# Stage-one order and the split last chunk in an eight-core transformer block

### Which function is being tuned?

```python
D_MODEL = 1024; BATCH = 4; SEQ = 4096; D_FF = 4096; SGU_LEN = 128; CHUNK = 64
h = rmsnorm(x, norm1_g)
p = h @ w_in                      # q | k | v | f_logit | u | sv | gates
logf = log_sigmoid(f_logit + b_f)
y_a = forgetting_attention(q, k, v, logf) @ w_a     # logits + c[t] - c[s], c = cumsum(logf), causal
# spatial gating: LayerNorm of gelu(sv), then a block-lower-triangular 128x128 mix over positions
y_b = (gelu(u) * (W_s @ layernorm(gelu(sv)) + b_s)) @ w_b
x = x + (sigmoid(g_a) * y_a + sigmoid(g_b) * y_b) @ w_o
h2 = rmsnorm(x, norm2_g)
x = x + square(relu(h2 @ w_up)) @ w_down
return rmsnorm(x, normf_g)
```

### Which lines change?

In stage one GpSimd's loads of wf and of two Wp tiles, and its memset of wsTb, stand after its second product instead of ahead of its first. 20 filling passes are added ahead of the first sv products, and 36 become 48 behind them. The transposes a6 to a11 stand earlier, ahead of some k units, centrings and mixings. In the last chunk, the down product, the sum, the squares, the norm, the output pieces and the stores go in two halves of 256 tokens.

```diff
-w16 x0.0 x0.1 n0 s0 s1 s2 s3 r0 c0 x1.0 x1.1 c1 c2 w36 n1 u0 ...
+w16 x0.0 x0.1 n0 w20 s0 s1 s2 s3 r0 c0 x1.0 x1.1 c1 c2 w48 n1 u0 ...
-... a3 k0 a4 a5 m8 c12 k1 a6 k7 a7 m9 k4 a8 a9 c13 q0 c14 a10 a11 c15 m10 m11 u15 ...
+... a3 k0 a4 a5 m8 k1 a6 a7 k7 a8 a9 c12 m9 a10 a11 k4 c13 q0 c14 c15 m10 m11 u15 ...
@@ tensor
+            def half_norm(h):
+                for kc in range(8):
+                    w.wait_ge(a_sq2, 57 + 8 * h + kc)
+                    ins = e.matmul(pss[:, h * 512:h * 512 + 256], onesb[:], sq2[:, kc * 512 + h * 256:kc * 512 + (h + 1) * 256], start=kc == 0, stop=kc == 7)
+                ins.then_inc(p_nrm2, 1)
+
+            def last_down():
+                w.wait_ge(a_rl, 128)
+                for j in range(16):
+                    h, dc = divmod(j, 8)
+                    w.wait_ge(v_dn, 213 + j)
...
+                    for n in (30, 31):
...
+                        for fc in range(4):
+                            w.wait_ge(g_a, 4 * n + fc + 1)
+                            c0 = fc * 512 + h * 256
+                            ins = e.matmul(pss[:, (4 + j % 4) * 512:(4 + j % 4) * 512 + 256], fdn[e8 % 2][:, fc * 1024 + dc * 128:fc * 1024 + (dc + 1) * 128],
+                                           aT[n % 4][:, c0:c0 + 256], start=fc == 0 and n == 30, stop=fc == 3 and n == 31)
+                    ins.then_inc(p_dn, 1)
+                    if j == 12:
+                        half_norm(0)
+                half_norm(1)
...
-            ffn_down(27)
-            norm2(7)
+            last_down()
@@ scalar
+            def half_rstd(h):
...
+                e.activation(out=tv2[:, h * 256:(h + 1) * 256], in_=pss[:, h * 512:h * 512 + 256], func=AF.Ln, scale=1.0, bias=epsT[:, 0:1]).then_inc(a_ln2, 1)
+                w.wait_ge(a_ln2, 8 + h)
+                e.activation(out=rs3[:, h * 256:(h + 1) * 256], in_=tv2[:, h * 256:(h + 1) * 256], func=AF.Exp, scale=-0.5).then_inc(a_rs2, 1)
...
+            for h in range(2):
+                for kc in range(8):
+                    if h == 1 and kc == 6:
+                        half_rstd(0)
+                    w.wait_ge(v_dn, 217 + 8 * h + kc)
+                    e.activation(out=sq2[:, kc * 512 + h * 256:kc * 512 + (h + 1) * 256], in_=xsl(kc, 3)[:, h * 256:(h + 1) * 256], func=AF.Square,
+                                 scale=1.0 / 32.0).then_inc(a_sq2, 1)
+            half_rstd(1)
@@ vector
+            for j in range(16):
+                h, dc = divmod(j, 8)
+                part = xsl(dc, 3)[:, h * 256:(h + 1) * 256]
+                w.wait_ge(p_dn, 217 + j)
...
+                e.tensor_tensor(part, pss[:, (4 + j % 4) * 512:(4 + j % 4) * 512 + 256], part, ALU.add).then_inc(v_dn, 1)
+                if j % 2:
+                    out_piece(2, j // 2)
+            last_pieces(0)
+            last_pieces(1)
@@ gpsimd, ahead of the first product
-            w.wait_ge(d_x[4], 16)
-            load(wf[:], wf_d[:, :], d_wf)
-            load(Wp[0][0][:], wpair_d[0, 0], d_Wp[0][0])
-            load(Wp[0][1][:], wpair_d[0, 1], d_Wp[0][1])
-            w.wait_ge(d_wsTb, 16)
-            e.memset(wsTb[64:128, :].rearrange("p (g i) -> p g i", i=128)[:, :, 0:64], 0.0).then_inc(g_ws, 1)
-            w.wait_ge(g_ws, 1)
@@ gpsimd, behind the second product
                     if blk == 1:
+                        w.wait_ge(d_x[4], 16)
+                        load(wf[:], wf_d[:, :], d_wf)
+                        load(Wp[0][0][:], wpair_d[0, 0], d_Wp[0][0])
+                        load(Wp[0][1][:], wpair_d[0, 1], d_Wp[0][1])
+                        w.wait_ge(d_wsTb, 16)
+                        w.wait_ge(g_vln, 2)
+                        e.memset(wsTb[64:128, :].rearrange("p (g i) -> p g i", i=128)[:, :, 0:64], 0.0).then_inc(g_ws, 1)
+                        w.wait_ge(g_ws, 1)
                         load(Wp[0][2][:], wpair_d[0, 2], d_Wp[0][2])
```

More of the change, by code:

```diff
@@ L59 @@
 STAGE1 = """
[L60 to L64, removed]
+w16 x0.0 x0.1 n0 w20 s0 s1 s2 s3 r0 c0 x1.0 x1.1 c1 c2 w48 n1 u0 x2.0 u1 x2.1 u2 u3 s4 c3 bias n2 s5 m0 x3.0 s6 x3.1
+f1 s7 u4 n3 m1 x4.0 u5 u6 x4.1 f0 v0 u7 r1 v2 f2 n4 x5.0 m2 x5.1 v3 v1 c4 f3 n5 x6.0 x6.1 c5 m3 q1 k3 v4 n6 s8 m4 u8
+u9 m5 x7.0 x7.1 c6 s9 s10 f4 f6 n7 c7 u10 k6 v5 f5 q4 u11 f7 z s11 u12 cum r2 u13 off v7 c8 c9 s12 s13 m6 u14 a0 c10
+a1 c11 s14 s15 r3 a2 m7 v6 a3 k0 a4 a5 m8 k1 a6 a7 k7 a8 a9 c12 m9 a10 a11 k4 c13 q0 c14 c15 m10 m11 u15 k2 m12 m13 k5
+score q6 m14 m15
 """
@@ L282, in build @@
         tv2 = at("tv2", 512, F32, OFF_B + 2 * KB)
+        rs3 = at("rs3", 512, F32, OFF_B + 6 * KB)
         pss = nc.alloc_psum_tensor("pss", [128, 8 * 512], F32)
@@ L691, in ffn_down @@
                     ins.then_inc(p_dn, 1)
+            def half_norm(h):
[8 more added lines that the diff above has]
+                    w.wait_ge(v_dn, 213 + j)
+                    if j == 3:
+                        w.wait_ge(a_ln2, 7)
+                    for n in (30, 31):
+                        e8 = ups[n][0]
+                        w.wait_ge(d_fdn[e8 % 2], 16 * (e8 // 2 + 1))
+                        for fc in range(4):
[7 more added lines that the diff above has]
+                half_norm(1)
             ffn_up(0)
@@ L856, in rstd2 @@
                 e.activation(out=rs2[:], in_=tv2[:], func=AF.Exp, scale=-0.5).then_inc(a_rs2, 1)
+            def half_rstd(h):
+                w.wait_ge(p_nrm2, 8 + h)
+                w.wait_ge(a_rs2, 7 + h)
+                e.activation(out=tv2[:, h * 256:(h + 1) * 256], in_=pss[:, h * 512:h * 512 + 256], func=AF.Ln, scale=1.0, bias=epsT[:, 0:1]).then_inc(a_ln2, 1)
+                w.wait_ge(a_ln2, 8 + h)
+                e.activation(out=rs3[:, h * 256:(h + 1) * 256], in_=tv2[:, h * 256:(h + 1) * 256], func=AF.Exp, scale=-0.5).then_inc(a_rs2, 1)
             def relus(n):
@@ L877, in _ @@
                 rstd2(3 + I)
-                squares2(4 + I)
-            rstd2(7)
+                if I < 3:
+                    squares2(4 + I)
+            w.wait_ge(p_nrm2, 7)
+            for h in range(2):
[6 more added lines that the diff above has]
+            half_rstd(1)
         @block.vector
@@ L1083, in _, with last_pieces @@
                 h2_piece(3, kc)
-            for d in range(28):
+            def last_pieces(h):
+                for kc in range(8):
+                    w.wait_ge(a_rs2, 8 + h)
+                    w.wait_ge(v_dn, 217 + 8 * h + kc)
+                    w.wait_ge(d_out[kc], 48)
+                    e.scalar_tensor_tensor(out=ostg[kc][:, h * 256:(h + 1) * 256], in0=xsl(kc, 3)[:, h * 256:(h + 1) * 256], scalar=gf(kc),
+                                           in1=rs3[:, h * 256:(h + 1) * 256], op0=ALU.mult, op1=ALU.mult).then_inc(v_o, 1)
+            for d in range(27):
                 I = d % 4
@@ L1094, in _ @@
                     out_piece(d - 25, 7)
-            for kc in range(8):
-                out_piece(3, kc)
+            for j in range(16):
+                h, dc = divmod(j, 8)
+                part = xsl(dc, 3)[:, h * 256:(h + 1) * 256]
+                w.wait_ge(p_dn, 217 + j)
+                w.wait_ge(v_dn, 192)
+                e.tensor_tensor(part, pss[:, (4 + j % 4) * 512:(4 + j % 4) * 512 + 256], part, ALU.add).then_inc(v_dn, 1)
[3 more added lines that the diff above has]
+            last_pieces(1)
         @block.gpsimd
@@ L1295, in _ @@
                 e.dma_start(out=xres[n % 7][:], in_=xown_d[n // 8, :, n % 8 * 512:(n % 8 + 1) * 512]).then_inc(d_xres[n % 7], 16)
-            for n in range(32):
+            for n in range(24):
                 I, kc = divmod(n, 8)
@@ L1299, in _ @@
                 e.dma_start(out=out_d[I, :, kc * 512:(kc + 1) * 512], in_=ostg[kc][:]).then_inc(d_out[kc], 16)
+            for h in range(2):
+                for kc in range(8):
+                    c0 = h * 256
+                    w.wait_ge(v_o, 25 + 8 * h + kc)
+                    e.dma_start(out=out_d[3, :, kc * 512 + c0:kc * 512 + c0 + 256], in_=ostg[kc][:, c0:c0 + 256]).then_inc(d_out[kc], 16)
             for i in range(8):
-                w.wait_ge(d_out[i], 64)
+                w.wait_ge(d_out[i], 80)
     return nc
```

### What did one profiled run look like?

The page is one execution under the profiler, slowest core; times in us unless marked ns, Lnnn a source line. Parts: engine busy times, 40 slices in busy tenths (PEclk is TensorE's granted clock), DMA queues, the critical chain, the costliest instruction groups (busy, mean ns, idle before and its releaser), DMA issues.

```text
span 1163.2 us, 22599 instructions; the slowest of 8 cores (1158.2 to 1163.2 us)
## 1 busy us (share of the span) xinstructions
PE 1115.3 (96%) x8122; PEld 581.0 (50%) x8256; DVE 468.2 (40%) x741; ACT 561.3 (48%) x743; POOL 278.5 (24%) x371
## 2 busy tenths in 40 slices
PE   6799989999999999999999999999999999999996
PEld 2265546666666665544444444444444444444442
DVE  2378653333333322152222466333444443331335
ACT  3688678888888889942222332111111111113332
POOL 1114323021011021052222003333333333333220
PEclk8899999999999999999999999999999999999998
DMA  7956021010010040075000834111111222130113
GB/s 191 219 194 150 2 43 31 2 34 3 1 35 2 2 71 13 2 125 121 1 1 1 191 109 73 37 37 37 37 37 37 37 37 41 33 57 17 73 73 145
DMA packets 19947, 68.35 MB, mean 59 GB/s; under 512 B 3056, under 2 KB 3216, under 8 KB 15632
## 3 DMA queue, kind: packets, MB, share of 16 engines
q0 software_dynamic: 6736, 31.51, 15.5%
q1 hardware_dynamic: 12816, 35.36, 9.6%
q10 hardware_dynamic: 288, 0.03, 0.0%
HBM read 89.27 MB, written 8.98 MB: 84 GB/s over the span
## 4 chain that ended last, share of the span: by engine, by line
PE 86%; DMA 5%; DVE 3%; issue 2%; ACT 2%; POOL 1%; SPq 0%; DVEq 0%; ACTq 0%; POOLq 0%
PE pss L670 19%; PE pss L689 19%; PE pss L461 10%; PE pss L361 6%; PE pss L523 5%; PE pss L654 5%; PE pss L358 4%; PE pss L620 4%; PE pss L615 4%; PE pss L579 2%; PE pss L574 2%; PE pss L547 2%; DMA xbuf<-xprev 2%; DMA xbuf<-xown 1%; PE pss L377 1%
## 5 line engine op out<-in xcount | busy, mean ns | idle before, releaser
L1090 DVE TENSOR_TENSOR x1T<-pss,x1T 128x512 f32<-128x512 f32 x224 | 154.2, 691 | 263.0 <-PE pss L689 244.0
L768 ACT ACTIVATE PT<-pss 128x1024 bf16<-128x1024 f32 x224 | 225.0, 1023 | 37.6 <-PE pss L461 25.6
L689 PE MATMUL pss<-aT,fdn 128*128 128x512 bf16 x1003 | 224.5, 379 | 1.9 <-DVE x1T L1090 0.8
L670 PE MATMUL pss<-h2T,fup 128*128 128x512 bf16 x1003 | 224.5, 379 | 1.1
L862 ACT ACTIVATE rl<-pss 128x512 f32<-128x512 f32 x128 | 76.4, 597 | 306.7 <-PE pss L670 305.2
L1214 POOL TENSOR_TENSOR aT<-rl 128x512 bf16<-128x512 f32 x128 | 133.9, 1046 | 261.1 <-ACT rl L862 261.1
L689 PEld LDWEIGHTS pss<-aT,fdn 128*128 128x128 bf16 x1024 | 100.0, 98 | 121.9 <-issue 1.2
L670 PEld LDWEIGHTS pss<-h2T,fup 128*128 128x128 bf16 x1024 | 100.2, 98 | 120.8
L523 PEld LDWEIGHTS pss<-V,PT 128*128 128x128 bf16 x2176 | 107.2, 97 | 62.8 <-issue 4.2
L523 PE MATMUL pss<-V,PT 128*128 128x65 bf16 x2176 | 118.3, 193 | 2.5 <-POOL PT L1162 1.6
L1162 POOL TENSOR_SCALAR_AFFINE_SELECT PT<-PT 128x128 bf16<-128x128 bf16 x128 | 37.3, 296 | 275.7 <-ACT PT L768 244.5
(11 more groups left out here) (152 smaller groups left out, 1170.8 us busy)
## 6 DMA issues: line engine op xcount, KB each, us to landing
xbuf<-xprev SPq DMA_DIRECT2D x8, 1024.0 KB, 7.4
xres<-xown SPq DMA_DIRECT2D x32, 256.0 KB, 5.2
fup<-w_up POOLq DMA_DIRECT2D x8, 1024.0 KB, 8.6
fdn<-w_down POOLq DMA_DIRECT2D x8, 1024.0 KB, 8.8
out<-ostg SPq DMA_DIRECT2D x32, 256.0 KB, 2.0
xbuf<-xown SPq DMA_DIRECT2D x6, 1024.0 KB, 6.6
Wb<-wmrg POOLq DMA_DIRECT2D x8, 768.0 KB, 13.6
Wp<-wpair POOLq DMA_DIRECT2D x12, 256.0 KB, 5.3
```

The costliest lines, as they stand in the source:

```text
L670: ins = e.matmul(ps(fc), fup[e8 % 2][:, kc * 512 + fc * 128:kc * 512 + (fc + 1) * 128], h2T[:, kc * T + I * 512:kc * T + (I + 1) * 512], s ...
L689: ins = e.matmul(ps(4 + dc % 4), fdn[e8 % 2][:, fc * 1024 + dc * 128:fc * 1024 + (dc + 1) * 128], aT[n % 4][:, fc * 512:(fc + 1) * 512], s ...
L768: e.activation(out=PT[k % 4][:, :], in_=ps(sb, 2), func=AF.Exp, scale=0.125).then_inc(a_e, 1)
L1090: e.tensor_tensor(xsl(dc, I), ps(4 + dc % 4), xsl(dc, I), ALU.add).then_inc(v_dn, 1)
```

### What were the times without the change?

| | us |
|---|---|
| median of 3 runs | 1165.34 |
| lowest run | 1165.23 |
| the profiled execution's own time | 1164.83 |
| its span (slowest core, core 4) | 1163.2 |
| spans of the eight cores | 1158.2 to 1163.2 |
| PE busy | 1115.3 (96%) |
| ACT busy | 561.3 (48%) |
| DVE busy | 468.2 (40%) |
| POOL busy | 278.5 (24%) |

### What was expected?

The prediction took TensorE, 96% busy, to bound the kernel. Its terms, 4.5 + 0.5 + 1 + 2 = 8 us off 1165.3, gave 1157.3 us, 8 times in 10 between 1152.5 and 1163.

### Faster or slower?

Faster: a run takes 0.81% less time than it did.

| | before | after |
|---|---|---|
| median, us (20 runs each) | 1166.04 | 1156.91 |
| lowest run, us | 1163.3 | 1153.43 |
| spans of the eight cores, profiled run, us | 1158.2 to 1163.2 | 1149.8 to 1157.0 |
| median core's span (worked out), us | 1161.25 | 1151.0 |

The ratio of after to before is 0.9919, 95% interval [0.9911, 0.9927]: 8.5 to 10.4 us faster. The forecast was 1157.3 us.

A forecast was written before the change was run, and what follows sets the result against it.

The forecast's parts named there:

- The chain behind GpSimd's wait: Stage one: with GpSimd's products first, ScalarE's chain moves some 6 us ahead; TensorE saves 2.9 + 2.2 = 5.1 us, counted 4.5.
- The filling passes: Stage one: 20 passes ahead let the first products run faster, by 1.2 us at most; counted as 0.5 us.
- The decay transposes: Moved earlier, they remove the first scores' 2.2 us wait for the decay rows' transfer; counted 1 us, as displaced projections are needed.
- The tail: Last chunk in halves: sixteen output pieces of 0.4 us end at 1157.8 instead of 1160.04, 2.2 us less; counted 2.
- The rival: Half-width matmuls expose weight loads, filling delays first products 4 us, chunk transfers eat the gain: 1168 us; no separate chance given.

### Why was the prediction right?

The main cause of the gain is that GpSimd's first two products no longer stand behind its wait for an input chunk. ScalarE's third centring waited 7.28 us for the first of those products, and in its program order the next rstd, the first eviction of a u projection and the next chunk's squares stand behind that centring. With the products ahead of the loads alone, the kernel ran at 0.9943 [0.9926, 0.996] of the time before, 6.6 us less of the 9.4 us that the whole change gave (0.9919 [0.9911, 0.9927]).

- **The chain behind GpSimd's wait: 5.1 us by the rows, counted as 4.5. Right mechanism, sized low.** It measured 6.6 us. The sum took the profiled core's wait for the u eviction (2.9 us) and one slow pass (2.2 us). Left out was the rest of the slow stretch: from 52 to 60 us that core's mean granted clock was 0.57, and the next six norm passes too took 2.54 us, against 1.90 us for seven at full clock with the products first. Timelines of TensorE, core 4, of before and of the run with the products first:

```profile
57.58 2.54 PE L348 MATMUL pss<-sq,onesb 128*128 128x512 bf16 x6 [0.22 <-issue]
```

```profile
54.46 1.90 PE L348 MATMUL pss<-sq,onesb 128*128 128x512 bf16 x7
```

The wait of ScalarE also differed from core to core, 4.1 to 7.9 us in the profiled execution, as the chunk lands at different times; a sum from one core holds for that core. The forecast took 0.6 us off because transfers might become the wait. One did, for 2.66 us on the slowest core, but the part gained more than was counted all the same.
- **The filling passes, matmuls whose result nobody needs: counted as 0.5 us, for faster first products. Missed: alone they gave nothing** (1.0001 [0.9991, 1.0012]). The first products did run faster, 7.07 us for 32 on seven of the eight cores in place of 8.5 to 10.0, which is more than the 1.2 us that the forecast set as the most. But the 20 passes ahead of them made them start 2.2 us later in the median, so they ended no sooner (26.7 us in the median, 26.5 before). With 48 in place of 36 passes behind them the u products took 7.07 us on all cores, where they had taken 7.07 to 9.19, and what that won was given back at ScalarE's wait for GpSimd, up to 10.5 us in that run. Beside the products first they gave no difference that could be measured either (0.9938 against 0.9943).
- **The decay transposes: counted as 1 us. Right**; alone they measured 1.5 us (0.9987 [0.9976, 0.9998], 0.2 to 2.8 us). The 2.2 us wait of the first scores went, and short waits of TensorE for the evictions between the transposes, 1.4 us in all where there had been 0.5, stand in its place.
- **The tail, the last chunk in two halves of 256 tokens: counted as 2 us. This is the step that failed.** Alone the halves measured 1.0 [0.999, 1.001] of the time before; the trace shows 0.6 to 0.7 us from the start of the last down product to the end of the span. The sum forecast where the last output piece would end, 21.9 us behind that start (before: 24.2), and it ended at 22.5. It then took for granted that the stores behind it would take as long as before. They had been 8 issues, one per 0.67 us piece, and 3.2 us from the last piece to the end. Now 16 issues on SyncE take 8.04 us, 0.5 us each, while the 16 pieces take 6.42 us, so the issues fall behind and the end comes 4.2 us behind the last piece. So 0.6 us of the forecast was lost ahead of the stores and 1.0 us in them. With every second store issued by the idle ScalarE the stretch behind the last piece took 2.2 to 2.3 us, and the tail 1.7 to 1.8 us less.
- **The rival, 1168 us, did not come about.** Its first half was that half-width matmuls no longer hide their weight loads: 104 of them took 11.52 us, 111 ns each, half of the 221 ns that 512 columns take (32 in 7.07 us). The Trainium skill, "TensorE: Matmul & The Clock Gate", section "Back-to-back issue gap", gives N/2.4 + 2.5 ns at full clock for an isolated matmul, by which 256 columns would take an estimated 109 ns, and about 131 ns for 512 columns in a stream of weight loads and matmuls. This stream's 111 and 221 ns agree with the first and not with the second; the measurement decides. Its second half was that the filling delays the first products by 4 us while the transfers eat the gain: the delay was 2.2 us at their start and 0.2 at their end, and with transfers among the waits the kernel still gained 9.4 us.

The terms 4.5, 0.5, 1 and 2 summed to 8 us. Measured one by one they are 6.6, 0, 1.5 and 0 (0.7 by the trace), 8.1 us, and the whole gave 9.4 with an interval of 8.5 to 10.4. So the sum was near by luck: one term too small and one too large offset each other. The difference between 8.1 and 9.4 us is less than the uncertainty of the first part alone, 4.7 to 8.6 us, so whether the parts help each other is open.

What the slow cores still wait for: in the profiled execution stage one ends 7.8 us later on the slowest core than on the fastest (first scores at 160.8 and 153.0 us). The squares of the last chunk's first half start 4.4 us later on that core (97.33 against 92.97 us). The other 3.4 us come with the second half: it lands after a wait of 3.9 us, against 0.3, and eight matmuls behind it take 3.05 us at a mean granted clock of 0.58. What this landing costs was read from the trace and not isolated by a run. It did not make the slowest core gain much less than the others, though the profiled pair looks like it (6.2 us shorter, against 10.2 for the median core): over 28 executions of before, recorded beside the experiments, and 17 of after, the median span of the slowest core went from 1164.9 to 1155.1 us, 9.8 less, and that of the median core from 1161.2 to 1151.0, 10.2 less.

### What carries over to other kernels?

An engine that both issues loads and computes puts its products behind the waits of its loads: look at what else waits on it, in order, before filling the idle time of the engine that seems to be the bottleneck. Filling passes kept the clock up here, but alone were worth nothing: those ahead of the first products delayed their start by as much as they sped them up, and what the others won was lost at a later wait for another engine. When work at the end is cut in halves, count the issues too: sixteen stores of 128 KB from one engine came 0.5 us apart, and half the bytes did not make an issue shorter (the instruction itself took 0.40 us in the median, against 0.33 us for the 256 KB stores of the same execution).

### What did the runs show of the hardware?

- One engine issued a store of 128 KB every 0.5 us (16 in 8.04 us), and two engines together 16 in 6.3 us, no longer the limit. The Trainium skill, "DMA: Bandwidth & Descriptors", section "Issuing engines are not separate DMA queues", says that issuing from several engines saves only the time that it takes to initiate the DMA, which is usually small against the DMA itself. The trace agrees that this time is what is saved; here it was not small: with 0.5 us per issue and 1.9 us from issue to landing, it was 1.7 to 1.8 us of the tail.
- The same 1 MB transfers of the other core's tokens took a median of 7.4 us from issue to landing on the slowest core of before and 9.7 us on that of after (7.0 to 7.9 and 8.0 to 9.7 us over the eight cores), and the last one on the slowest core 10.99 us before, 11.70 after, and 13.04 with only the products first and the filling added. From 41 to 60 us the DMA engines of cores 0 and 4 in after are shown as 0.97 to 1.04 busy. That the cores take bandwidth from each other would fit, but no run here isolates it.
